# Inverse roots by logarithm and exponential on ScalarE, sums of squares between the last products, first tiles taken one by one

### Which function is being tuned?

```python
def rmsnorm(x, g):
    y = x * lax.rsqrt(jnp.mean(x * x, axis=-1, keepdims=True) + RMS_EPS)
    return y * g

def adaln(x, g, shift, scale):
    return rmsnorm(x, g) * (1 + scale) + shift

def half_ffn(y, m, idx, norm, w13, w2):
    return y + 0.5 * m[idx + 2] * swiglu(adaln(y, norm, m[idx], m[idx + 1]), w13, w2)

def hgrn2_readout(o, g, gain):
    return rmsnorm(o, gain).reshape(...) * jax.nn.silu(g)

def mla_queries(qa, p):                       # 4 heads, 128 + 64 wide
    q = (rmsnorm(qa, p['q_a_norm']) @ p['w_uq']).reshape(..., MLA_HEADS, MLA_QK)
    return rmsnorm(q[..., :128], p['q_nope_norm']), rmsnorm(q[..., 128:], p['q_rope_norm'])

def mla_keys(kva, kr, p):
    kv = (rmsnorm(kva, p['kv_a_norm']) @ p['w_ukv']).reshape(..., MLA_HEADS, 256)
    return rmsnorm(kv[..., :128], p['k_nope_norm']), rmsnorm(kr, p['k_rope_norm']), kv[..., 128:]

def layer(...):
    # c, c_ctx -> m, m_c: nine shift, scale and gate vectors: silu(c) @ ada_w + ada_b
    x = half_ffn(x, m, 0, ffn1_norm, ffn1_w13, ffn1_w2)
    h = adaln(x, mix_norm, m[3], m[4])
    z = h @ w_in                              # q, zf, zb, v, g, hyena, qa, kva, kr, gates
    y_a = hgrn2_readout(recurrence(z), ...)
    y_b = hyena(z, filters)                   # convolution by products with sine and cosine matrices
    y_c = attention(mla_queries(z), mla_keys(z))
    x = x + m[5] * ((sigmoid(g_a) * (y_a @ w_br_a) + ... b ... + ... c ...) @ w_out)
    x = half_ffn(x, m, 6, ffn2_norm, ffn2_w13, ffn2_w2)
```

### What does the change do?

- Each square root on ScalarE followed by a reciprocal on VectorE becomes a logarithm and an exponential of minus half of it, both on ScalarE: in the six norms of the stream, in the readout and in the latent attention. For the heads the two are written in a staggered order.
- The sums of squares of the next norm are taken between the chunks of the last down products (and of the last projection of the mixer), in a PSUM bank held for them; the last two tiles come after.
- The first product of the mixer waits tile by tile, and its norm applies the context's scale and shift one tile behind the product. In the first chunk of a wide feed-forward half M3 is taken third.
- `ADA` is dealt out anew, with the same number of vectors in all.

```diff
-ADA = {(0, 0): ([2, 1] * 11, [3] * 8), (0, 1): ([1] * FT, [2] * 8), (1, 0): ([1] * FT, [2, 1, 1, 1, 2, 1, 1, 2])}
+ADA = {(0, 0): ([2, 1] * 8 + [2, 1, 2, 2, 2, 2], [3] * 7 + [1]), (0, 1): ([1] * 20 + [2] * 2, [2] * 6 + [1] * 2), (1, 0): ([1] * 20 + [2] * 2, [2, 1, 1, 1, 1, 1, 1, 1])}
...
 # TensorE
+        def norm_after(l, w):
+            return (l, w + 1) if w < 2 else (l + 1, 0)
...
-            def norm(l, w):
+            def stat(l, w, tiles):
                 W = widths[l, w]
-                b = bank(("stat", l, w))
-                for d in range(DT):
+                for d in tiles:
+                    if d == 0:
+                        held.append(bank(("stat", l, w)))
+                    b = held[0]
                     squared.wait(pe, (l, w, d))
                     last = mm(ps[b][:, 0:W], ones[1024][:, :], hT[:, d, 0:W], start=d == 0, stop=d == DT - 1)
...
+                if m3_third:
+                    products = products[0:2] + products[5:6] + products[2:5] + products[6:7]
...
+                        if hf and j:
+                            stat(*norm_after(l, w), range(2 * j - 2, 2 * j))
+                stat(*norm_after(l, w), range(DT - 2, DT))
...
                 for k in range(DT):
+                    if (kind, j) == ("zf", 0):
+                        h_ready.wait(pe, (l, 1, k))
+                        h_ctx_ready.wait(pe, (l, 1, k))
...
-                h_ready.wait(pe, (l, 1, DT - 1))
-                h_ctx_ready.wait(pe, (l, 1, DT - 1))
...
 # after each tile of the last projection of the mixer
+                    if d >= 2:
+                        stat(l, 2, range(d - 2, d - 1))
+                stat(l, 2, range(DT - 2, DT))
...
 # ScalarE, norms of the stream
-                do(A(root[:, 0:W], src[:, 0:W], ACT.Sqrt, bias=eps_t[:, :]), freed(("stat", l, w)))
+                do(A(root[:, 0:W], src[:, 0:W], ACT.Ln, bias=eps_t[:, :]), freed(("stat", l, w)))
+                do.settle()
+                do(A(root[:, 0:W], root[:, 0:W], ACT.Exp, scale=-0.5), inv_rms.of((l, w)))
...
 # ScalarE, heads of the latent attention (the readout alike)
-                    for h in range(H):
-                        src = full(act, ("ms", l, bt, h))
-                        do(A(m_root[0:p, h, 0:width], src[0:p, 0:width], ACT.Sqrt, bias=eps_t[0:p, :]),
-                           freed(("ms", l, bt, h)))
+                    for h in range(H + 1):
+                        if h < H:
+                            src = full(act, ("ms", l, bt, h))
+                            do(A(m_root[0:p, h, 0:width], src[0:p, 0:width], ACT.Ln, bias=eps_t[0:p, :]),
+                               freed(("ms", l, bt, h)))
+                        if h:
+                            act.wait_ge(*freed(("ms", l, bt, h - 1)))
+                            r = m_root[0:p, h - 1, 0:width]
+                            do(A(r, r, ACT.Exp, scale=-0.5), m_inv_rms.of((l, bt, h - 1)))
...
 # VectorE
-                dve.wait_ge(*freed(("stat", l, w)))
-                then(nc.vector.reciprocal(root[:, 0:W], root[:, 0:W]))
+                inv_rms.wait(dve, (l, w))
...
+                def ctx_affine(d):
+                    scaled.wait(dve, (l, w, d))
+                    do(ts(hT[:, d, S:T], hT[:, d, S:T], gain_s[:, l, w, d, 1:2], mod[:, l, 3 * w * DT + d, 1:2],
+                          ALU.mult, ALU.add), h_ctx_ready.of((l, w, d)))
...
-                        dve.wait_ge(*freed(("ms", l, bt, h)))
+                        m_inv_rms.wait(dve, (l, bt, h))
                         r = m_root[0:p, h, 0:width]
-                        then(nc.vector.reciprocal(r, r))
```

More of the change, by code:

```diff
@@ L229, in build @@
         squared = signal("squared", [(l, w, d) for l, w in LW for d in range(DT)])
+        inv_rms = signal("inv_rms", LW)
         scaled = signal("scaled", [(l, w, d) for l, w in LW for d in range(DT)])
@@ L251, in build @@
         q_decayed = signal("q_decayed", LDIR)
+        o_inv_rms = signal("o_inv_rms", [(l, h) for l in range(L) for h in range(H)])
         ya_done = signal("ya_done", [(l, h) for l in range(L) for h in range(H)])
@@ L262, in build @@
         m_squared = signal("m_squared", BATCH)
+        m_inv_rms = signal("m_inv_rms", BATCH)
         m_normed = signal("m_normed", BATCH)
@@ L292, in build @@
         bank_uses = [0] * 8
-        rr = [0]
+        rr, held = [0], []
+        def norm_after(l, w):
+            return (l, w + 1) if w < 2 else (l + 1, 0)
         block = ctx.enter_context(nc.Block())
@@ L304, in bank @@
                 if b is None:
+                    while rr[0] % 8 in held:
+                        rr[0] += 1
                     b = rr[0] % 8
@@ L330, in warm, with seven @@
                     bank_uses[b] += 1
-            def norm(l, w):
+            def stat(l, w, tiles):
                 W = widths[l, w]
-                b = bank(("stat", l, w))
-                for d in range(DT):
+                for d in tiles:
+                    if d == 0:
+                        held.append(bank(("stat", l, w)))
+                    b = held[0]
                     squared.wait(pe, (l, w, d))
                     last = mm(ps[b][:, 0:W], ones[1024][:, :], hT[:, d, 0:W], start=d == 0, stop=d == DT - 1)
-                last.then_inc(ps_full[b], 1)
-            def seven(c, key, nk, left, right, ready):
+                    if d == DT - 1:
+                        last.then_inc(ps_full[b], 1)
+                        held.clear()
+            def seven(c, key, nk, left, right, ready, m3_third=False):
                 sums = w_sum[c % 2][:, 0:3 * nk * P].rearrange("p (s k n) -> p s k n", s=3, k=nk)
@@ L345, in seven @@
                             ("M3", sums[:, 2], right["22"]), ("M4", left[3], right["T4"]))
+                if m3_third:
+                    products = products[0:2] + products[5:6] + products[2:5] + products[6:7]
+                summed = False
                 for name, weight, moving in products:
-                    if name == "M6":
+                    if name in ("M6", "M3") and not summed:
                         w_summed.wait(pe, c)
+                        summed = True
                     b = bank(key + (name,))
@@ L368, in h_is_ready @@
                                     h_ready.wait(pe, (l, w, k if name == "M1" else n + k))
+                                elif name == "M3":
+                                    h_ctx_ready.wait(pe, (l, w, n + k))
                                 elif name == "M6" and k == 0:
@@ L372, in ffn @@
                         wt = weights(c)[:, 0:UP_CHUNK].rearrange("p (q k n) -> p q k n", q=4, k=n)
-                        seven(c, ("up", l, f, hf, j), n, [wt[:, i] for i in range(4)], right, h_is_ready)
+                        seven(c, ("up", l, f, hf, j), n, [wt[:, i] for i in range(4)], right, h_is_ready,
+                              m3_third=(hf, j) == (0, 0))
                     m = HALVES[hf] // 2
@@ L696, in merge @@
                     used(c, ("out", l, d))
+                    if d >= 2:
+                        stat(l, 2, range(d - 2, d - 1))
+                stat(l, 2, range(DT - 2, DT))
             warm()
+            stat(0, 0, range(DT))
             for l in range(L):
-                norm(l, 0)
                 ffn(l, 0)
-                norm(l, 1)
                 mixer_in(l)
@@ L707, in _ @@
                 merge(l)
-                norm(l, 2)
                 (ffn if (l, 1) in FAST else ffn_narrow)(l, 1)
@@ L817, in _, with squares @@
             A = nc.scalar.activation
+            def squares(l, w, tiles):
+                W = widths[l, w]
+                ready = x_ready(l, w)
+                for d in tiles:
+                    act.wait_ge(*ready[d])
+                    do(A(hT[:, d, 0:W], xT[:, d, 0:W], ACT.Square), squared.of((l, w, d)))
             def norm(l, w):
                 W = widths[l, w]
[L821 to L824, removed]
+                squares(l, w, range(0 if w == 2 or (l, w) == (0, 0) else DT - 2, DT))
                 src = full(act, ("stat", l, w))
-                do(A(root[:, 0:W], src[:, 0:W], ACT.Sqrt, bias=eps_t[:, :]), freed(("stat", l, w)))
+                do(A(root[:, 0:W], src[:, 0:W], ACT.Ln, bias=eps_t[:, :]), freed(("stat", l, w)))
+                do.settle()
+                do(A(root[:, 0:W], root[:, 0:W], ACT.Exp, scale=-0.5), inv_rms.of((l, w)))
                 for d in range(DT):
@@ L847, in ffn @@
                                 do(A(pre[s][:, S:T], pre[s][:, S:T], ACT.Silu), activated.of((l, f, hf, j, 1)))
+                            elif hf and j:
+                                squares(*norm_after(l, 2 * f), range(2 * j - 2, 2 * j))
             def ffn_narrow(l, f):
@@ L912, in hgrn_out @@
                     do(A(o_sq[:, h, 0:W], src[:, 0:W], ACT.Square), freed(("o", l, h)))
-                for h in range(H):
-                    src = full(act, ("ostat", l, h))
```

(30 more changed lines are left out.)

### What does the profiler show before the change?

How to read it: one execution, slowest core, us unless ns; L and a number is a source line. 1 busy time by engine, 2 the same in 40 slices (tenths; PEclk the granted TensorE clock), 3 DMA queues, 4 the chain that set the end, 5 groups by cost and what they waited for, 6 DMA issues and landing times.

```text
span 3112.5 us, 28007 instructions
## 1 busy us (share of the span) xinstructions
PE 2839.5 (91%) x11160; PEld 2084.1 (67%) x11160; DVE 1692.3 (54%) x3161; ACT 481.4 (15%) x883; POOL 0.2 (0%) x4
## 2 busy tenths in 40 slices
PE   3999998999696799998999989999899777798999
PEld 2888883554472344447888878888658544387888
DVE  8888893277655501117777777767616635511000
ACT  2000001233303300001000020001113312201000
POOL 0000000000000000000000000000000000000000
PEclk7999999999696799999999999999999868699999
DMA  5444441210200012222333423424223020043344
GB/s 214 155 173 151 158 163 62 74 68 24 71 1 21 1 61 81 74 90 97 144 125 139 159 85 124 154 103 151 86 81 109 24 71 10 11 151 133 135 154 144
DMA packets 50466, 313.57 MB, mean 101 GB/s; under 512 B 5025, under 2 KB 6049, under 8 KB 25633
## 3 DMA queue, kind: packets, MB, share of 16 engines
q1 hardware_dynamic: 50336, 311.79, 27.8%
HBM read 310.72 MB, written 1.05 MB: 100 GB/s over the span
## 4 chain that ended last, share of the span: by engine, by line
PE 85%; DVE 11%; issue 2%; ACT 2%; DMA 0%; SPq 0%; DVEq 0%; ACTq 0%
PE ps L352 38%; PE ps L418 9%; PE ps L680 8%; PE ps L399 5%; PE ps L684 4%; PE ps L693 3%; PE ps L409 2%; DVE R L1449 2%; PE ps L451 2%; PE ps L576 2%; PE ps L565 1%; PE ps L433 1%; DVE R L1060 1%; PE ps L537 1%; PE ps L337 1%
## 5 line engine op out<-in xcount | busy, mean ns | idle before, releaser
L352 PE MATMUL ps<-R,ring 128*128 128x256 f32 x2112 | 485.9, 380 | 0.0
L352 PEld LDWEIGHTS ps<-R,ring 128*128 128x128 f32 x2112 | 402.1, 190 | 54.8 <-DVE R L1174 0.2
L418 PE MATMUL ps<-hT,ring 128*128 128x512 f32 (+1 forms) x960 | 348.6, 522 | 23.9 <-issue 23.9
L1060 DVE CUSTOM_DVE_ANT_0 R<-R 128x1024 f32<-128x1024 f32 x288 | 336.2, 1218 | 0.7 <-DMA R<-in_ada 0.7
L352 PE MATMUL ps<-R 128*128 128x256 f32 x1320 | 308.5, 384 | 15.7 <-DVE R L1142 15.7
L418 PEld LDWEIGHTS ps<-hT,ring 128*128 128x128 f32 x960 | 183.9, 194 | 175.4 <-issue 166.4
L352 PEld LDWEIGHTS ps<-R 128*128 128x128 f32 x1320 | 253.9, 193 | 51.7 <-issue 16.8
L352 PE MATMUL ps<-hT,ring 128*128 128x256 f32 x1056 | 245.8, 387 | 25.9 <-ACT hT L829 25.9
L680 PE MATMUL ps<-hT,ring 128*128 128x512 f32 (+1 forms) x768 | 255.7, 486 | 0.7 <-ACT R L859 0.7
L352 PEld LDWEIGHTS ps<-hT,ring 128*128 128x128 f32 x1056 | 205.4, 195 | 57.3 <-issue 28.3
L352 PE MATMUL ps<-hT,R 128*128 128x256 f32 x1056 | 238.7, 379 | 0.0
(11 more groups left out here) (211 smaller groups left out, 2978.8 us busy)
## 6 DMA issues: line engine op xcount, KB each, us to landing
ring<-in_up SPq DMA_DIRECT2D x88, 1024.0 KB, 4.9
ring<-in_merge SPq DMA_DIRECT2D x24, 1536.0 KB, 6.3
ring<-in_proj SPq DMA_DIRECT2D x34, 1024.0 KB, 4.9
R<-in_ada SPq DMA_DIRECT2D x60, 512.0 KB, 5.8
R<-in_ada SPq DMA_DIRECT2D x22, 1024.0 KB, 7.0
ring<-in_down SPq DMA_DIRECT2D x12, 1536.0 KB, 6.4
ring<-in_down SPq DMA_DIRECT2D x12, 1280.0 KB, 5.6
R<-in_ada SPq DMA_DIRECT2D x8, 1536.0 KB, 8.4
```

The source lines that it names most:

```text
L352: last = mm(ps[b][:, 0:S], weight[:, k, :], moving[k], start=k == 0, stop=k == nk - 1)
L418: last = mm(ps[b][:, 0:W], wt[:, k, (j % 2) * P:(j % 2 + 1) * P], hT[:, k, 0:W], start=k == 0, stop=k == DT - 1)
L1060: ins = nc.vector.tensor_tensor_reduce(out=product, in0=src[:, j, :], in1=c_row[:, s, :], scale=1.0, scalar=0.0, op0=ALU.mult, op1=ALU.add ...
```

### How long did it take before?

| | |
|---|---|
| time, median of 3 runs | 3113.99 us (3111.58 to 3117.31) |
| the profiled execution | 3114.35 us, span 3112.5 us |
| TensorE busy | 2839.5 us (91%) |
| VectorE busy | 1692.3 us (54%) |
| ScalarE busy | 481.4 us (15%) |
| chain that ended last | PE 85%, DVE 11%, issue 2%, ACT 2% |

### Faster or slower?

Faster: a run takes 1.1% less time than it did.

The kernel took 3078.31 us (median of 4 runs, 3070.42 to 3081.3) against 3113.03 us before (median of 4 runs too): a ratio of 0.9892, 95% interval 0.9866 to 0.9917, or 34.7 us less. The profiled execution has a span of 3079.5 us, 33.0 less than before.

The account below looks back on a forecast made before the run. TensorE bounds the kernel (91% busy), standing still behind a ScalarE and VectorE chain where the change acts. Terms 2 + 5 + 3.4 + 5.6 + 9.4 + 5 - 7.5 = 23 us gave 3091 us, range 3045 to 3106.

Parts of the forecast that it names:

- one gain that did not exist: Readout norm ahead of the Hyena taps: gains about 5 us, below TensorE's wait there of 20.5.
- Function tables alternate: Attention heads: logarithm and exponential likelier alternate between tables, six loads and eight passes per four heads, 13 us against 16.
- The attention's norms: Latent attention: about 5 us gained in layer 0, 3 given back in the half-width layer 1.
- The layer 0 term: Latent attention of layer 0, with squares and copies still queued behind: about 5 us gained.
- The norms of the stream: Inverse roots in the norms: the first gains 3.4 us, the others 1.4 each at full width, together 5.6.
- First tiles: After norms: projecting tile by tile gains 4.7 us twice, 9.4; the third product put ahead of the sums gains 5.
- That term: Wide feed-forward halves: the third product ahead of the sums covers 1.75 us of each 5.2 us wait, three times: 5.
- The mixers' part: Mixers' first products: projecting tile by tile overlaps the 7 us product with the scaling, 4.7 us twice, 9.4.
- Sums between the products: Last products before a norm: they end 5.2 us later, the tail shortens by less; charged 1.5 us five times, 7.5.

### Why was the prediction right?

**The measured outcome.** The kernel became 34.7 us faster (3113.03 to 3078.31 us; ratio 0.9892, interval 0.9866 to 0.9917) for two separate reasons of about the same size. One is the order of the first products after a norm. With only this undone (the mixer's first product waiting for all eight tiles, the context columns scaled last, and M3, a product of each wide feed-forward half that takes no sums of inputs, as the sixth of seven) the kernel took 3098.23 us, 19.9 more. The other is the inverse root without a reciprocal. With only square roots and reciprocals back it took 3093.05 us, 14.7 more. Every run of either lies above every run of the change, but the runs of the two overlap (3089.18 to 3101.53 and 3089.35 to 3095.03 us), so which is the larger is not shown. Together they are 34.6 us; that this meets the 34.7 so closely is luck, as the runs of one kernel differ by up to 12 us. Added up from the waits and stages of the traces, the order gives 17.3 us (6.0 in each of two mixers, 1.8 in each of three wide halves) and the roots 14.8 (3.6 at the start, 1.4 in each of four norms, 10.4 and -4.8 in the attention). The rest of the change, sums of squares between the last products and the dot products dealt out anew, has no gain: undone one at a time, these gave 3075.04 and 3075.81 us. The forecast was 3091 us in a range of 3045 to 3106; it held, with the right main mechanisms, one gain that did not exist, and terms of the wrong size on both sides that in part cancel.

**Function tables alternate.** The forecast took it as the likelier case that logarithm and exponential need a table load of 1.28 us at each change. They do: loads went from 40 to 102. The Trainium skill, "ScalarE: Activation LUTs", section "Table sets: the hidden batching unit", says that one set holds both functions and that a logarithm followed by an exponential needs one load. The trace does not agree: each change between the two has a row of 1283 ns, and each change back another. Which table each load brought is in no trace here, so why they alternate stays open. That section's rule is to batch calls by set, and taking the two as functions of different sets it is borne out: with the four logarithms of a group ahead of its four exponentials the kernel took 3047.37 us, 30.9 less than the change.

**The attention's norms.** The forecast had 5 us gained in layer 0 and 3 lost in layer 1. It was 10.4 gained (97.8 to 87.4 us up to the first scores) and 4.8 lost (69.4 to 74.2). The mechanism was right: a group of four heads, two passes each and five loads between them, is a chain of 11.9 us on ScalarE, against about 16 on VectorE at 512 columns. At 256 columns the reciprocal is 1.75 us and not 3.35, and two loads and an exponential (1.28, 1.28 and 0.42 us) cost more than it. The layer 0 term was undersized by 5 us; 2.4 of them are the three norms ahead of the heads, which the sum had left out (stretch up to the value products 12.5 us before, 10.1 after).

**The readout.** The forecast gave this 5 us, as a part of TensorE's wait of 20.5 us ahead of the Hyena taps that would end with a faster readout norm. This step failed. The wait is put down to "issue" in the profile, and it was 21.4 us after the change. The taps need two loads, 2 MB of tables and 0.5 MB of weights, issued when the readout's last product is done and landing 9.5 and 12.9 us later; in layer 0 the second lands at 812.7 us, and the taps start at 812.75. With square root and reciprocal back in the readout alone, TensorE started the taps with two reciprocals still undone, and the kernel took 3077.4 us, no difference.

**The norms of the stream.** Forecast: 1.4 us in each of four, 3.4 at the start. The trace shows 4.1 us from root to first scaled tile before and 2.7 after, and a start 3.6 us shorter. Right.

**First tiles.** Forecast: 9.4 us in two mixers and 5 from M3, 14.4 in all; measured 19.9. TensorE's wait ahead of the mixers' first products fell from 23.9 to 8.9 us, and the wait for VectorE's input sums in the first chunk of the three wide feed-forward halves from 15.7 to 9.1. For M3, which was put ahead of the products that need the input sums, the forecast took one product of four weights (1.75 us) as cover; the wait fell by 2.2 each time, and by 1.8 counted against the kernel with only the order undone. That term was right. The mixers' part was undersized: with the order undone each first product waits 10.4 us and not 4.45, 6.0 us more where the forecast had 4.7. About 2 us of the 19.9 are TensorE's granted clock at the start of the second wide half (1.00 in the change, 0.50 and then 0.69 with the order undone), and no effect of the order that any run shows.

**Sums between the products.** The forecast charged 7.5 us, 1.5 in each of five norms, for taking sums of squares between the last products: these end later, and the time from them to the root shortens by less. The size was far too large. In one piece the kernel took 3.3 us less, and since the intervals overlap (0.9865 to 0.9908 against 0.9866 to 0.9917) this is no shown loss; what is shown is that nothing was gained. The traces say why. TensorE was not idle in the stage before, and in one piece its eight sums take 7 us, in which VectorE and ScalarE finish the last tile unseen. After the three wide halves the products end 3.4 us later in the change and the sums behind them are 3.4 us shorter: no loss at all. After the two mixers the change loses 0.3 and 1.0 us, 1.3 in all.

**The dot products.** Taking vectors out of the last down chunk lets the last update of x run earlier, but they went into the last up chunks, and the first down chunks were held up. With the old deal the stage of the first feed-forward half is 2.3 us longer, as the last sums wait 2.2 us for their squares; with the new one TensorE waits 0.6 us ahead of the first down chunk in two halves. In the whole time no difference shows.

Added up, the forecast's sum of 23 us had 5 us in the readout that were not there. It charged 7.5 us for moved sums where the medians differ by 3.3 (not clear of noise), and it left 5.5 us of the first tiles and 3.6 of the attention out. That comes to 31 us; the other 3 to 4 us are not assigned, and are no more than the runs of one kernel differ.

### What carries over to other kernels?

- Before a root on VectorE is replaced by two functions on ScalarE, count the table loads that the order of the passes makes: the same eight passes took 11.9 us alternating and 6.8 us grouped.
- After a norm, let the consumer wait tile by tile, and put first the products whose inputs are there first: that was 19.9 us here, no less than was gained by replacing the reciprocals.
- A wait put down to "issue" next to a busy VectorE can be a wait for a load. Look at what was issued just before it.

### What did the hardware show besides?

- A table load and the pass behind it follow each other closely: load at 957.65, exponential at 958.95, 1.30 us later. The Trainium skill, "ScalarE: Activation LUTs", section "What ACT_TABLE_LOAD costs", gives about 2.66 us for a switch, 1283 ns of load and about 1380 ns of drain; the trace here agrees on the load (1.28 us) and shows no drain beside it.
- The same stretch of 80 matmuls in the readout ran at two granted clocks. Before the change it took 10.7 us at 0.85 of full speed (2.4 GHz; the lower level is 1.2), and after it 9.2 us at 1.00. In both, TensorE had stood still for 2.26 us just ahead. Rows of busy time by stretch (us of the stretch, busy us of PE, PEld, DVE, ACT and POOL with counts, granted clock, DMA share, GB/s), first of the kernel before:

```profile
802.50:813.20 10.70, 10.70 (x81) 10.70 (x82) 0.00 (x0) 3.26 (x6) 0.00 (x0) 0.85 0.00 0
```

and of the kernel after, the readout and the first feed-forward products:

```profile
790.20:799.40 9.20, 9.16 (x81) 9.19 (x82) 0.00 (x0) 3.26 (x6) 0.00 (x0) 1.00 0.00 0
...
65.00:70.00 5.00, 4.89 (x15) 4.05 (x16) 3.31 (x6) 0.42 (x1) 0.00 (x0) 0.66 0.00 0
```

and of the kernel with the sums in one piece, whose first feed-forward began 0.8 us later:

```profile
66.00:71.00 5.00, 5.00 (x24) 4.41 (x25) 3.43 (x7) 0.42 (x1) 0.00 (x0) 1.00 0.02 3
```

In the Hyena stage of layer 0 the same 64 matmuls took 11.2 us at 0.60 in the kernel after and 8.4 us at 0.82 in the one with square roots and reciprocals back; that stage was 3.6 us shorter there. So such a flip was worth 1 to 4 us of the span, in either direction. Why it comes in one run and not in the other was not settled, and differences of that size between stages should not be read as the change's.
